# A two-layer hybrid model on one core: signal spectra ahead of the filter spectra, identity products in the waits of routing and combination

## The chip, the cores and the metric

The kernel runs on one core of a Trainium2 chip. The metric is the device time of one execution in microseconds (us); lower is better. All arithmetic is float32. The engines are named as the profile names them: PE is TensorE (PEld its weight loads), DVE is VectorE, ACT is ScalarE, POOL is GpSimd, SP is SyncE, which here only issues DMAs.

## The reference, cut to what matters

Two layers over 528 tokens (16 meta tokens and 512) of width 1024. Layer 0 is an attention mixer, layer 1 a mixer of a long convolution and a short one; each is followed by a mixture of 32 experts, of which each token takes two. The mixer of layer 1 and the experts are what the change touches:

```python
def fft_long_conv(z, k_freq, bias):
    zf = jnp.fft.rfft(z32, n=2 * L, axis=1)
    y = jnp.fft.irfft(zf * k_freq[None], n=2 * L, axis=1)[:, :L]
    return (y + z32 * bias.astype(jnp.float32)).astype(z.dtype)

def hyena_conformer_mixer(...):
    p = y @ w_in
    v, *gates = jnp.split(depthwise_conv(hy_in, short_w, short_b), HY_ORDER + 1, axis=-1)
    k_freq = jnp.fft.rfft(hyena_filters(...), axis=0)
    z = v
    for o in range(HY_ORDER):                      # 2 orders
        z = gates[o] * fft_long_conv(z, k_freq[:, o], hy_bias[o])
    a, g = jnp.split(cf_in, 2, axis=-1)
    c = depthwise_conv(a * jax.nn.sigmoid(g), dw_w, dw_b)
    c = jax.nn.silu(layernorm(c, ln_g, ln_b))      # the conformer branch
    return jnp.concatenate([z, c], axis=-1) @ w_out
```

`hierarchical_moe` picks a group by softmax over 4 groups, two of its 8 experts, and adds their gated outputs.

## The kernel before, in words

The program is a row of blocks. Within a block every engine runs its own list in the order written, held together by semaphores; between two blocks all engines meet. Nothing is scheduled automatically: the order of the code is the order of the work. The blocks, with their start in the trace: attention layer (0 us), its output projection (310), experts of layer 0 (388), combination and next norm (662), input projection and short convolutions of the mixer (694), the block of the long convolution (851), the output projection of its z half (1080.6), experts of layer 1 (1121), last combination (to 1445).

**The block of the long convolution** (L1937 to L2291) does the two Fourier convolutions by matrix products, and the conformer branch beside them. Names: `filters(o, t)` (L1970, products at L1980) makes chunk t of three of the filters of order o into PSUM banks 0 to 3; `fold_filters` (L2190) on DVE multiplies them by the decay `dec` into `tm` (L2203), forms sums and differences `uv` (L2210) and one half of `FS` (L2212), while POOL adds the other half of `FS` (L2166). `turn_z` (L1983) transposes the folded signal, ACT copies it to `zt`. `filter_spectrum` (L2011, products L2023, L2028, L2036, L2041) and `z_spectrum` (L2049, products L2059, L2065) multiply by the table `dft`; ACT scales the filter spectrum into `CD` (L2132). `multiply_spectra` (L2215) on DVE (L2229, L2232, L2234) and POOL (L2178) gives `product` for the spectra m = 0 to 4; `inverse` (L2069, products L2080) turns it back, `unfold` (L2240) adds and gates, `fold` (L1744) folds for the next order. The conformer branch: `channel_sums` (L1949, products L1952) for mean and variance, square root and Silu on ACT (L2145, L2149), reciprocal and scaling on DVE (L2272, L2274), `conformer_out` (L1955, eight jobs of four products L1960, banks 6 and 7) and `add_conformer` (L1964, L1968).

The order on PE before: mean, filters 0, transposes, variance, filters 1; then it waits for the Silu of the conformer branch; two of its eight jobs, filters 2, the other six jobs; then the filter spectrum of order 0, the z spectrum, and for each of four channel chunks the filters of order 1 and the inverse; then filter spectrum, transposes, z spectrum and four inverses of order 1. Every `fold_filters` after the first waits, before it touches `tm`, until POOL has read the previous `uv`:

```python
if n:
    dve.wait_ge(s_uv, 2 * n)
    dve.wait_ge(s_fs, 2 * n)
```

**Experts.** `route_phase` turns router logits into places on DVE, with a few small products of PE between (L504 to L520, then `bases` L633, `extras` L639). PE waits in this stage for the choices `M` (`s_M`), for the ranks (`s_mine`) and for the gathered rows of the first pair of experts. Then it turns the rows of a pair (L716), runs `hidden` (L724, L725) for one expert, turns the hidden rows (L734) and runs `output` (L742, L743) of the expert before. SP loads the weights of expert e + 6 into the slot that expert e frees: w1 and w3 after its `hidden`, w2 after its `output`. POOL gathers pairs 0 and 1, then scatters the token rows (L789), waits for all of these, and only then gathers pair 2 (L455), whose slot is rows of `xn`.

**Combination of layer 0** (`combine_phase`): POOL gathers the experts' outputs, DVE adds (L988) and scales (L187), PE transposes the scaled rows of five token tiles (L197), ACT and DVE copy them. The next block begins with the input projection (L1804).

## Time and profile before

| | us |
|---|---|
| median of 3 runs | 1437.99 |
| lowest and highest | 1437.68, 1452.5 |
| the profiled execution's own time | 1447.65 |
| its span, first to last instruction | 1445.50 |
| block of the long convolution, from 851.3 to 1080.3 | 229.0 |
| PE busy, share of the span | 1190.9 (82%) |
| PE weight loads busy | 764.2 |
| DVE busy | 561.7 (39%) |
| mean granted clock of PE | 0.923 of full |

All times of the trace are in microseconds from the start of the span. A timeline row gives start, duration, engine, line and operation, merged with its like neighbours; in brackets stands how long the engine idled before it and what ended that.
### The profile page before, as it was taken

To read this page: it belongs to the slowest core of one execution; us is meant where nothing else is said; L and a number is where in the kernel's file an instruction comes from. 1 tells how busy PE (TensorE), PEld (TensorE's weight loads), DVE (VectorE), ACT (ScalarE), POOL (GpSimd) and SP (SyncE) were. 2 spreads that over 40 slices of the span, in tenths; PEclk is the share of its full clock that TensorE was granted. 3 is DMA by queue.
4 is the path that set the end of the run, shared out by engine and by line. 5 is a ranking of instruction groups with operands and counts; after the bars stand their busy time and mean duration, and the time that the engine had idled before them with its cause. 6 is when DMAs were issued, how large, how long until landed. Compare 5 with 4: busy or idle time off the path is not lost. (4 is left out here: it accounts for less than half of the span.)

```text
span 1445.5 us, 16249 instructions
## 1 busy us (share of the span) xinstructions
PE 1190.9 (82%) x6394; PEld 764.2 (53%) x6394; DVE 561.7 (39%) x1062; ACT 270.5 (19%) x510; POOL 215.4 (15%) x264
## 2 busy tenths in 40 slices
PE   6999888779779998772899987978889689977770
PEld 5784566445445555441688863334355445544530
DVE  2401486542321211114468986068153412211114
ACT  3000455421111111002221132200202101110001
POOL 1110120200042121113000002022010322211102
PEclk9999899889879999996799998989999699999995
DMA  7300039536268999975322310000029789999955
GB/s 264 108 15 0 12 98 318 187 145 254 115 249 344 418 418 417 419 326 201 108 73 73 113 63 0 0 0 1 1 84 384 268 337 418 418 417 418 405 201 197
DMA packets 73593, 299.48 MB, mean 207 GB/s; under 512 B 30013, under 2 KB 30525, under 8 KB 47208
## 3 DMA queue, kind: packets, MB, share of 16 engines
q1 hardware_dynamic: 58728, 272.36, 48.8%
q0 software_dynamic: 14464, 25.49, 4.9%
q8 instruction: 55, 0.90, 0.3%
q10 hardware_dynamic: 320, 0.52, 0.2%
q14 instruction: 26, 0.21, 0.0%
HBM read 291.27 MB, written 48.96 MB: 235 GB/s over the span
## 5 line engine op out<-in xcount | busy, mean ns | idle before, releaser
L724 PE MATMUL ps<-m_w,m_xgT 128*64 128x256 f32 x1056 | 250.3, 392 | 47.4 <-DMA m_w<-in_moe_w 43.1
L725 PE MATMUL ps<-m_w,m_xgT 128*64 128x256 f32 x1056 | 251.0, 393 | 0.0
L724 PEld LDWEIGHTS ps<-m_w,m_xgT 128*64 128x64 f32 x1056 | 147.0, 142 | 144.3 <-issue 86.4
L1804 PE MATMUL ps<-yT_c,c_w 128*128 128x264 f32 x640 | 148.0, 396 | 0.6 <-PEq L957 0.6
L725 PEld LDWEIGHTS ps<-m_w,m_xgT 128*64 128x64 f32 x1056 | 147.2, 142 | 0.0
L742 PE MATMUL ps<-m_w,m_hT 128*64 128x512 f32 x264 | 129.1, 612 | 16.9 <-issue 15.5
L1804 PEld LDWEIGHTS ps<-yT_c,c_w 128*128 128x128 f32 x640 | 125.0, 196 | 23.7 <-issue 1.8
L743 PE MATMUL ps<-m_w,m_hT 128*64 128x512 f32 x264 | 130.2, 617 | 0.0
L800 POOL DMA_INDIRECT ys_rows<-rows,m_y_rows x64 | 63.6, 994 | 368.1 <-DVE rows L772 367.5
L768 DVE COPY m_hT<-ps 128x128 f32<-128x128 f32 x66 | 19.2, 291 | 249.2 <-PE ps L734 249.2
L772 DVE COPY rows<-ps 128x512 f32<-128x512 f32 x66 | 45.7, 692 | 146.6 <-PE ps L743 146.6
L755 ACT ACTIVATE m_sg<-ps 64x256 f32<-64x256 f32 x66 | 24.8, 375 | 389.0 <-PE ps L725 389.0
L1852 DVE SCALAR_TENSOR_TENSOR cc<-glu,cf_w,cc 128x528 f32<-128x528 f32 x120 | 82.6, 761 | 0.0
L1122 PE MATMUL ps<-yT_a,a_w 128*128 128x264 f32 (+2 forms) x352 | 80.4, 392 | 0.6 <-PEq L253 0.6
L1122 PEld LDWEIGHTS ps<-yT_a,a_w 128*128 128x128 f32 x352 | 67.9, 193 | 12.7 <-issue 1.1
L742 PEld LDWEIGHTS ps<-m_w,m_hT 128*64 128x64 f32 x264 | 31.3, 138 | 61.6 <-issue 58.5
L342 PE MATMUL ps<-qkT,mT 128*128 128x512 f32 x128 | 58.2, 609 | 3.8 <-DVE h L368 3.8
L176 ACT ACTIVATE rows<-h 128x1024 f32<-128x1024 f32 (+1 forms) x23 | 24.3, 1055 | 170.3 <-DVE h L2340 74.6
L197 PE MATMUL ps<-ident,rows 128*128 128x128 f32 (+1 forms) x80 | 16.6, 377 | 41.5 <-DVE rows L187 41.5
L751 ACT COPY m_xgT<-ps 128x1024 f32<-128x1024 f32 (+1 forms) x34 | 33.6, 987 | 87.1 <-PE ps L716 81.6
L2080 PE MATMUL ps<-idft,product 128*128 128x265 f32 x160 | 38.3, 398 | 3.9 <-DVE product L2234 3.9
L342 PEld LDWEIGHTS ps<-qkT,mT 128*128 128x128 f32 x128 | 24.3, 196 | 32.4 <-issue 27.6
(343 smaller groups left out, 1679.5 us busy)
## 6 DMA issues: line engine op xcount, KB each, us to landing
m_w<-in_moe_w SPq DMA_DIRECT2D x198, 1024.0 KB, 24.6
ys_rows<-in_zeros SPq DMA_DIRECT2D x24, 512.0 KB, 23.5
c_w<-in_wc SPq DMA_DIRECT2D x20, 512.0 KB, 3.5
a_w<-in_wa SPq DMA_DIRECT2D x13, 512.0 KB, 5.2
xs_rows<-in_zeros SPq DMA_DIRECT2D x8, 512.0 KB, 7.7
qkT<-in_a_w_out SPq DMA_DIRECT2D x8, 512.0 KB, 23.6
xt_rows<-rows SPq DMA_DIRECT2D x8, 512.0 KB, 3.1
h<-in_x SPq DMA_DIRECT2D x4, 512.0 KB, 5.8
```

The source lines that it names most:

```text
L342: last = pe.matmul(ps[:, j % OUT_BANKS, :], x[:, k, cols(i - 1)], w, start=k == 0, stop=k == KC - 1)
L724: pe.matmul(ps[C, bank, 0:HID], x[:, c, :], w1[r][:, c, :], start=c == 0, stop=c == KC - 1)
L725: last = pe.matmul(ps[UP, bank, 0:HID], x[:, c, :], w3[r][:, c, :], start=c == 0, stop=c == KC - 1)
L742: pe.matmul(ps[C, 5, :], hT[:, c, :], w2[r][:, c, 0:512], start=c == 0, stop=c == 1)
L743: last = pe.matmul(ps[UP, 5, :], hT[:, c, :], w2[r][:, c, 512:D], start=c == 0, stop=c == 1)
L751: act.copy(xgT[:, n % 2, :, columns], xT_banks[:, :, columns]).then_inc(s_txc, 1)
L772: dve.tensor_copy(yb[:, u, :], ps[:, 5, :]).then_inc(s_yd, 1)
L800: pool.indirect_dma_start(ys_halves, bass.IndirectOffsetOnAxis(idy[:, e:e + 1], 0), yb[:, e % 2, :], None, bounds_check=2 * SLOTS - 1, oob ...
L1122: last = pe.matmul(ps[:, 2 * s + n, 0:at.stop - at.start], wr[:, w, c, :], yT[:, c, at], start=c == 0, stop=c == KC - 1)
L1804: last = pe.matmul(ps[:, 2 * s + n, 0:HT], wr[:, j % R, c, :], yT[:, c, n * HT:(n + 1) * HT], start=c == 0, stop=c == KC - 1)
L1852: ins = dve.scalar_tensor_tensor(out=cc[:, c, :], in0=x, scalar=cw[:, c, k:k + 1], in1=cc[:, c, :], op0=ALU.mult, op1=ALU.add)
L2080: last = pe.matmul(ps[:, 4 + 2 * (c % 2) + g, 0:FL], product[:, 2 * m + g, c * P:(c + 1) * P], idft[:, 2 * m + g, :], start=m == 0, stop=m ...
```

## The change

It does four things.

1. In the block of the long convolution, PE makes all three filter chunks of order 0 in a row, then the z spectrum of m = 0 and 1 (banks 4 to 7), then the filter spectrum (banks 0 to 3 in both orders), then the z spectrum of m = 2 and 3, the channel sums of the variance, and the z spectrum of m = 4. DVE folds the three chunks in a row, only then subtracts the mean and squares, multiplies the spectra 0 and 1, forms the variance, and multiplies 2 to 4.
2. The rest of the conformer branch goes behind: root on ACT after the first `scale_spectrum`; reciprocal and scaling on DVE after the last unfold of order 0; Silu after the transposes of order 1; the eight jobs of the output product between and behind the inverses of order 1, in the banks 2, 3, 0, 1 by turns. Its weights are loaded into `FS` once `FS` is no longer read, the weights of the z half of the output into `dft` and `w3`.
3. In `fold_filters` the wait for POOL's sum (`s_fs`) stands behind the product with the decay, ahead of the sums.
4. `keep_busy(pe, count, bank)` issues products of the identity with itself (128 x 128 by 512 columns) whose result nobody reads: in `route_phase` 5 ahead of the wait for `M`, 1 ahead of the wait for `mine`, 3 after `bases`, and in the combination of layer 0 8 ahead of the first tile and 2 ahead of each later one.

```diff
+        def keep_busy(pe, count, bank):
+            for _ in range(count):
+                pe.matmul(ps[:, bank, :], ident[:, :], ident[:, :].unsqueeze(1).to_broadcast([P, 4, P]), start=True, stop=True)
...
+                keep_busy(pe, 5, SPARE_BANK)
                 pe.wait_ge(s_M, 1)
...
                 last.then_inc(s_nt, 1)
+                keep_busy(pe, 1, SPARE_BANK)
                 pe.wait_ge(s_mine, 1)
...
                         bases(pe)
+                        keep_busy(pe, 3, SPARE_BANK)
                         turn_pair(pe, 0)
...
+                                keep_busy(pe, 2 if t else 8, 2 * t % 8)
                                 turn_rows(pe, t, t, xn, 2 * t % 8)
...
-                        for k in range(HYC):
-                            sp.dma_start(wo_cc[:, k, :], A["c_w_out"][(HYC + k) * P:(HYC + k + 1) * P, :]).then_inc(s_wc, 16)
                         sp.dma_start(lg[:, :, :], A["ln_gb"]).then_inc(s_lng, 16)
...
+                        sp.wait_ge(s_sp, 6)
+                        for k in range(HYC):
+                            sp.dma_start(wo_cc[:, k, :], A["c_w_out"][(HYC + k) * P:(HYC + k + 1) * P, :]).then_inc(s_wc, 16)
...
                         turn_z(pe, 0)
+                        filters(pe, 0, 1)
+                        filters(pe, 0, 2)
+                        pe.wait_ge(s_tables, 16 * 6)
+                        pe.wait_ge(s_mu, 1)
+                        z_spectrum(pe, 0, (0, 1))
+                        pe.wait_ge(s_zero, 1)
+                        filter_spectrum(pe, 0)
+                        z_spectrum(pe, 0, (2, 3))
+                        pe.wait_ge(s_cx, 2)
                         pe.wait_ge(s_sq, 1)
                         channel_sums(pe, sq, s_s2)
-                        filters(pe, 0, 1)
-                        pe.wait_ge(s_wc, 16 * HYC)
                         pe.wait_ge(s_ms, 1)
-                        pe.wait_ge(s_out, HYC)
-                        for j in range(2):
-                            conformer_out(pe, j)
-                        filters(pe, 0, 2)
-                        for j in range(2, JOBS):
-                            conformer_out(pe, j)
...
-                        filter_spectrum(pe, 0)
-                        z_spectrum(pe, 0)
+                        z_spectrum(pe, 0, (4,))
...
+                        pe.wait_ge(s_wc, 16 * HYC)
+                        pe.wait_ge(s_out, HYC)
+                        pe.wait_ge(s_cx, FC + 2)
                         for c in range(HYC):
+                            if c < HYC - 1:
+                                conformer_out(pe, 2 * c)
+                                conformer_out(pe, 2 * c + 1)
                             inverse(pe, 1, c)
+                        conformer_out(pe, JOBS - 2)
+                        conformer_out(pe, JOBS - 1)
...
                         if n:
                             dve.wait_ge(s_uv, 2 * n)
-                            dve.wait_ge(s_fs, 2 * n)
...
+                        if n:
+                            dve.wait_ge(s_fs, 2 * n)
                         for k, op in enumerate((ALU.add, ALU.subtract)):
...
+                        for t in range(FT):
+                            fold_filters(dve, 0, t)
+                        dve.wait_ge(s_fs, 2 * FT)
...
-                        fold_filters(dve, 0, 0)
+                        multiply_spectra(dve, 0, range(0, 2))
                         dve.wait_ge(s_s2, 1)
                         dve.tensor_scalar(halves(mu), pair(3), 1.0 / HYW, EPS, ALU.mult, ALU.add).then_inc(s_ms, 1)
...
+                        multiply_spectra(dve, 0, range(2, FC))
```

PE at the start of the block of the long convolution, before. L1980 are filter chunks, L1994 transposes, L1952 channel sums, L1960 the conformer's jobs, L2023 the filter spectrum:

```order
L1952 MATMUL ps<-cc,ones 128x264 x8
L1980 MATMUL ps<-w3f,hidf 128x512 x4
L1994 MATMUL ps<-ident,z_folded 128x128 x16
L1994 MATMUL ps<-ident,h 128x128 x4
L1952 MATMUL ps<-CD,ones 128x264 x8
L1980 MATMUL ps<-w3f,hidf 128x512 x4
L1960 MATMUL ps<-product,cc 128x512 x8
L1980 MATMUL ps<-w3f,hidf_tail 128x512 x4
L1960 MATMUL ps<-product,cc 128x512 x24
L2023 MATMUL ps<-FS,dft 128x512 x8
```

The same place after the change, where L1962 is channel sums, L1993 filter chunks, L2007 transposes, L2070 and L2076 the z spectrum, L2034 the filter spectrum:

```order
L1962 MATMUL ps<-cc,ones 128x264 x8
L1993 MATMUL ps<-w3f,hidf 128x512 x4
L2007 MATMUL ps<-ident,z_folded 128x128 x16
L2007 MATMUL ps<-ident,h 128x128 x4
L1993 MATMUL ps<-w3f,hidf 128x512 x4
L1993 MATMUL ps<-w3f,hidf_tail 128x512 x4
L2070 MATMUL ps<-zt,dft 128x512 x8
L2076 MATMUL ps<-h,dft_tail 128x512 x4
L2034 MATMUL ps<-FS,dft 128x512 x8
```

The conformer's 32 products are gone from here, the third filter chunk follows the second directly, and a part of the z spectrum stands ahead of the filter spectrum.

PE at the end of the block, before, where L2059 and L2065 are the z spectrum, L2080 the inverses and L2321 the output projection of the next block:

```order
L2059 MATMUL ps<-zt,dft 64x512 x4
L2065 MATMUL ps<-h,dft_tail 64x512 x2
L2080 MATMUL ps<-idft,product 128x265 x40
L1937 UNCONDITIONAL_BRANCH
L2313 UNCONDITIONAL_BRANCH
L2321 MATMUL ps<-dft,hy 128x512 x2
```

And after, where L1973 are the conformer's jobs, L2093 the inverses and L2343 the output projection:

```order
L2070 MATMUL ps<-zt,dft 64x512 x4
L2076 MATMUL ps<-h,dft_tail 64x512 x2
L1973 MATMUL ps<-FS,cc 128x512 x8
L2093 MATMUL ps<-idft,product 128x265 x10
L1973 MATMUL ps<-FS,cc 128x512 x8
L2093 MATMUL ps<-idft,product 128x265 x10
L1973 MATMUL ps<-FS,cc 128x512 x8
L2093 MATMUL ps<-idft,product 128x265 x20
L1973 MATMUL ps<-FS,cc 128x512 x8
L1946 UNCONDITIONAL_BRANCH
L2335 UNCONDITIONAL_BRANCH
L2343 MATMUL ps<-dft,hy 128x512 x2
```

The 32 products now stand here, three groups of eight between the inverses and one behind them.

PE at the start of the experts' block of layer 1, after the change, where L247 are products of the identity and the others the small products of routing:

```order
L843 UNCONDITIONAL_BRANCH
L247 MATMUL ps<-ident 128x512 x5
L510 MATMUL ps<-m_xgT,later 128x160
L512 MATMUL ps<-m_xgT,ones 128x128
L512 MATMUL ps<-m_xgT,ones 128x96
L512 MATMUL ps<-m_xgT,ones 128x64
L512 MATMUL ps<-m_xgT,ones 128x32
L515 MATMUL ps<-ones,m_xgT 32x1 x5
L247 MATMUL ps<-ident 128x512
L523 MATMUL ps<-m_x_fresh 64x16 x16
L527 MATMUL ps<-m_xgT,ones 128x32 x5
```

Before the change the same rows stand there without those of L247.

## Rows read from the trace of the kernel before

**Rows 1.** The page, part 2: busy share in tenths of 40 slices of the span

```profile
DMA  7300039536268999975322310000029789999955
```

**Rows 2.** Timeline of PE, first order: start us, us, line, out<-in, count, idle before

```profile
851.28 3.80 PE L1952 MATMUL ps<-cc,ones 128*128 128x264 f32 x16 [3.43 <-PEq L1757]
...
865.02 3.60 PE L1980 MATMUL ps<-w3f,hidf 128*128 128x512 f32 x8
878.32 9.84 PE L1960 MATMUL ps<-product,cc 128*128 128x512 f32 x16 [9.70 <-ACT cc L2149]
...
891.43 20.80 PE L1960 MATMUL ps<-product,cc 128*128 128x512 f32 x48
913.16 7.11 PE L2023 MATMUL ps<-FS,dft 128*128 128x512 f32 x16 [0.93 <-issue]
...
935.49 7.11 PE L2059 MATMUL ps<-zt,dft 128*128 128x512 f32 x16 [1.47 <-ACT CD L2132]
...
964.20 6.13 PE L1980 MATMUL ps<-w3f,hidf 128*128 128x512 f32 x8 [7.82 <-DVE product L2234]
```

**Rows 3.** Timeline of DVE, the same stretch

```profile
860.53 2.28 DVE L2203 TENSOR_TENSOR tm<-ps,dec 128x2048 f32<-128x2048 f32 x1
...
868.21 0.70 DVE L2270 TENSOR_SCALAR CD<-ps 128x528 f32<-128x528 f32 x1
...
875.59 2.28 DVE L2203 TENSOR_TENSOR tm<-ps,dec 128x2048 f32<-128x2048 f32 x1
877.91 2.36 DVE L2210 TENSOR_TENSOR fil_uv<-tm 128x1024 f32<-128x1024 f32 x2
...
951.86 1.29 DVE L2229 TENSOR_TENSOR tm<-ps,CD 128x512 f32<-128x512 f32 x2 [1.00 <-PE ps L2065]
...
961.71 2.35 DVE L2234 TENSOR_TENSOR product<-tm 32x512 f32<-32x512 f32 x2
```

**Rows 4.** Timeline of POOL, the same stretch

```profile
880.35 3.38 POOL L2166 TENSOR_TENSOR FS<-fil_uv 128x1024 f32<-128x1024 f32 x1 [9.85 <-DVE fil_uv L2210]
```

**Rows 5.** Timeline of PE, second order and the start of the output projection

```profile
1000.59 10.16 PE L2023 MATMUL ps<-FS,dft 128*128 128x512 f32 x16 [3.29 <-POOL FS L2166]
...
1014.42 7.13 PE L2023 MATMUL ps<-FS,dft 128*128 128x512 f32 x16 [2.60 <-ACT CD L2132]
...
1024.01 3.63 PE L2036 MATMUL ps<-FS,dft 128*32 128x512 f32 x16 [1.38 <-ACT CD L2132]
...
1053.99 3.85 PE L2080 MATMUL ps<-idft,product 128*128 128x265 f32 x16
1061.79 16.04 PE L2080 MATMUL ps<-idft,product 128*128 128x265 f32 x64 [3.95 <-DVE product L2234]
1080.62 2.59 PE L2321 MATMUL ps<-dft,hy 128*128 128x512 f32 x4 [2.79 <-PEq L1937]
...
1085.83 1.88 PE L2321 MATMUL ps<-dft,hy 128*128 128x512 f32 x4
```

**Rows 6.** Windows: length, PE, PEld, DVE, ACT, POOL busy, PEclk, DMA share, GB/s

```profile
410.20:416.80 6.60, 6.46 (x32) 3.54 (x32) 0.00 (x0) 1.37 (x2) 5.07 (x6) 0.55 0.04 2
1127.40:1136.90 9.50, 8.00 (x66) 7.60 (x66) 4.98 (x18) 0.00 (x0) 1.64 (x2) 0.50 1.01 423
1143.90:1149.00 5.10, 5.05 (x33) 2.94 (x34) 0.00 (x0) 1.30 (x2) 3.88 (x5) 0.73 0.05 0
1150.00:1153.60 3.60, 3.60 (x34) 2.21 (x33) 0.00 (x0) 1.01 (x1) 0.33 (x1) 1.00 0.91 328
```

**Rows 7.** Timeline of PE, routing and first pairs of experts, second layer

```profile
1127.45 0.90 PE L504 MATMUL ps<-m_xgT,later 128*128 128x160 f32 x2 [6.83 <-DVE m_xgT L599]
...
1166.53 1.97 PE L716 MATMUL ps<-ident,rows 128*128 128x128 f32 x8 [6.32 <-DMA rows<-xt_rows,x_rows]
```

**Rows 8.** Timeline of POOL, the same stretch

```profile
1157.96 1.03 POOL L455 DMA_INDIRECT rows<-xt_rows,x_rows  x1 [7.64 <-DMA xs_rows<-rows,posx]
```

**Rows 9.** Timeline of PE, first products of the mixer projection

```profile
707.12 2.02 PE L1788 MATMUL ps<-feat,w1f 33*64 33x265 f32 x4 [3.17 <-DMA neg_time_tail<-in_neg_time]
```

146 lines of the change are left out of this document (72 added, 74 removed).

## The prediction

> **What bounds the kernel now.** I read the page first, then the timeline of PE block by block, then DVE and POOL where PE waits, then windows for the granted clock. The page's DMA row [rows 1] shows the two expert stages with 9s: there the weights bound the time. The block of the long convolution has 0 to 2 there: it is bound by the engines. In it PE has three losses. It idles 9.70 us for the conformer's Silu (line L1960 at 878.32), then runs 16 records in 9.84 us where 48 take 20.80, so it also pays 2.9 us at a low clock. It idles 7.82 us for the products of m = 4 (964.20), and 3.95 us for the same in order 1 [rows 2, 5]. An idle of 2.60 us (1014.42) is followed by 16 records in 7.13 us, an idle of 3.29 us (1000.59) by 16 in 10.16 us [rows 5]: so a wait of over some 3 us costs 3 us more. The reader should see that PE and DVE take turns here, so the sum has to be made along a chain and not from busy shares. Windows show routing at a granted clock of 0.50, the 1.2 GHz level, and the first expert of each layer mostly at it: 6.46 and 5.05 us busy where the second expert of layer 1 takes 3.60 at 1.00 [rows 6].
>
> **Part 1, first half of the block, to the first filters of order 1.** Before, from 851.28 to 964.20: 112.9 us [rows 2]. Now, along the chain. Channel sums 3.6 and filter chunk 0, 3.6: 858.5. DVE folds chunk 0 in 7.68 us (860.53 to 868.21) [rows 3]: 866.2. The product of chunk 1 takes 2.28: 868.5. Chunk 2 on PE can begin only here, because it writes the banks that this product reads. PE had the transposes and chunk 1 until about 864.9, so it idles 3.7 us: nearer to the 3.29 that cost a fall than to the 2.60 that did not. So chunk 2 takes 6.1 us, as at 964.20, and not 3.6 as at 865.02 [rows 2]: 874.7. DVE's product and sums, 2.28 + 2.36, and POOL's sum, 3.38 [rows 3, 4], end at 882.9. The z spectrum of m = 0 and 1 fills that wait: 8.2 us a pair (1014.42 to 1024.01 less the 1.38 idle) [rows 5]. So the filter spectrum starts at 883.0 in place of 913.16. It took 22.3 us to the z spectrum at 935.49 [rows 2]; now all its parts use banks 0 to 3, so it gets the two waits for ACT that order 1 has, 2.60 and 1.38 us [rows 5]: 26.3 us, to 909.3. The second pair of z, 8.2: 917.5. Here the change puts something in the way: channel sums, 3.8, and the variance, 0.7, stand ahead of the DVE products of m = 2 to 4, which took 12.2 us (951.86 to 964.06) [rows 2, 3]. That gives 934.3 and 934.4 for the filters of order 1, against 964.20: **-29.8 us** (-32.3 if the clock holds at chunk 2, and the same 7.8 us idle as before at the end). The moved wait for POOL is in this sum: with it ahead of the product, the product of chunk 1 would start with the end of POOL's sum, 3.38 after the sums of chunk 0, some 2 us later.
>
> **Part 2, from there to the first inverse of order 1.** Same lists, so 89.8 us again (964.20 to 1053.99). DVE gets 6.6 us more (reciprocal, four scalings, router scale), behind the last unfold and ahead of products that wait for the z spectrum; the filter spectrum of order 1 alone, 1000.59 to some 1028 [rows 5], covers them, and the Silu lies behind ACT's copies and before 1053.99. The conformer's weights, 2 MB, are asked for when the filter spectrum is done, 25 us ahead of their use, at an empty DMA [rows 1]. I take 0. If that cover went, PE would wait behind the z spectrum for the last Silu: 3 to 5 us; at the other end 0.
>
> **Part 3, the end.** Eight jobs of 3.44 us (48 records in 20.80) [rows 2] are 27.5; 80 records of inverses at about 0.23 (16 in 3.85 with the pipe's end) [rows 5] are 18; the last addition 0.7: 46.2 us against 26.3 (1053.99 to 1080.3): **+19.9**. The waits of 3.95 and of the last unfold lie beside them. The next block then starts without an idle of 2.79: its first two groups took 5.2 us (1080.62 to 1085.83), two of 1.88 take 3.8 [rows 5]: **-1.5**. The weights of the first four experts come beside that block and had landed before its end; they take a time that 1.5 us less does not uncover.
>
> Sum of the block: -11.4 us.
>
> **Part 4, identity products.** One is of the form of a filter product: 0.9 us at the high level (four in 3.60), up to 1.7 at the low. Five take 4.3 us of the 6.83 us for which PE waits for `M` [rows 7], and leave 2.5 idle, below the 2.60 that did no harm; if the clock is low they take up to 8.6 and delay by 1.8. The small products of routing, 8.0 us busy at 0.50 [rows 6], would halve; on the path of the places that is 3 us. Three more fill a part of the wait for the rows of pair 0. The first expert goes from 6.46 to 3.60 in layer 0 and from 5.05 in layer 1 [rows 6], its transposes from 1.97 [rows 7] to about half: -3.9 and -2.4. What counts for the end is when SP may ask for the weights of expert 6, since after that DMA is full, and that is the end of `hidden` of expert 0. Against it: PE stops again for pair 2, 6.32 us [rows 7], whose gather POOL issues only when the scatters have landed, 7.64 us after its last one [rows 8], behind those same weights; so that point moves with the first expert too. Bounds: layer 0 from +1.8 to -3.9, layer 1 from +1.8 to -2.4, and beyond that -6.3 if the scatters land ahead of the weights. I take -3.6 and -2.4: **-6.0**.
>
> The rows show the gather of pair 2 landing 8 us after its issue, while weights stream (its PE wait ends at 1166.5) [rows 7, 8]. The Trainium skill (DMA: Bandwidth & Descriptors, "Issuing engines are not separate DMA queues") says that transfers started by different engines run on the same 16 DMA engines and interleave. By that, an earlier gather of pair 0, issued while weights of experts 4 and 5 stream at 1.01, lands when these do, and routing's 3 us are worth nothing before the first expert; the trace agrees. The sum above therefore counts no gain of the gather itself; without the rule it would be 3 us a layer more.
>
> **In the combination** PE gets 8 products in an idle stretch and 2 ahead of each tile. Whatever PE wins, the next block's second job waits for constants by DMA at 707.12 after 3.17 us idle [rows 9]; PE would only wait longer. Bounds -0.6 (faster last transposes) to +0.9 (one product's length in the way of the last tile). I take 0.
>
> **The sum**: -11.4 - 6.0 = -17.4 on the profiled execution's 1447.65 (span 1445.50, some 2 us around it), 1430.3. The median is 0.9933 of it: **1420.7 us**, 1.2% faster. A measurement tells about 1% from no change.
>
> **Rivals.**
> - The kept products bring nothing, because the clock falls again in the wait for the rows of pair 0 or the landing of weights decides: only -11.4, 1426.7 us. For it: PE is still idle for 2 us and more in that wait, behind the three kept products. Against: the five products ahead of `M` fill the idle in which the clock fell before. 24%.
> - In layer 1 the scatters land before the weights of expert 6 are asked for: the last scatter ended at 1150.3 (1157.96 less 7.64) and expert 0 at about 1149.0 [rows 6, 8], and the scatters would now be 3 us earlier. The 6.32 goes too: -23.7, 1414.4 us. 13%.
> - Less in the block: the waits of 2.60 and 1.5 in the filter spectrum of order 0 each bring a fall of the clock, 3 us each, and routing gives 1: -6.4, 1431.6 us. The 2.60 survived once in the trace, by little. 11%.
> - Slower: one mechanism, the clock staying at its low level in order 0 from chunk 2 on. PE has 45 us of work from there to the channel sums, of which 2.5 are counted at low; all of it low costs 42 us more: +25 with part 4, about 1463 us. It decides from 17 us of low work on. Against: after each fall in the trace the records are fast again some 5 us of work later (after 1000.59 the next 16 take 7.13). 3%.
> - The change does not do what it says, that is, the early z spectrum waits for the table `dft`: the table is asked for in the block before, and the conformer's 2 MB that were loaded beside its end are asked for later now; its chance is in the third rival's.
>
> The Trainium skill (TensorE: Matmul & The Clock Gate, "What's actually happening") says that the number of slow products at a start differs between runs of one kernel. By that the falls I placed by comparing 3.7 with 3.29 and 2.60 may each come out the other way. No run here shows it; the range is not made from it.
>
> **How the numbers follow.** Forecast 49%, rivals 24, 13, 11, 3. Range: 1407 (the second rival with the clock held at chunk 2 as well and some more) to 1433 (the third rival and a little). The forecast spreads over 1415 to 1427, so some of it lies within 1% (above 1423.6): 0.49 x 0.85 + 0.13 + 0.24 x 0.2 = 0.60 faster, 0.03 slower, 0.37 within.
>
> **What would show it.** Block of the convolution about 219 us long in place of 229; filter spectrum starting 32 us after the block's start; an idle of 3.7 us before the third chunk; DVE's products of m = 2 behind the variance; at the end PE without idle; the next block's first groups at 1.88. In routing PEclk 1.00 around the ranks and in the first expert; the weights of expert 6 asked 2 to 4 us earlier after the block's start. Wrong if the conformer's jobs wait for Silu or for their weights, if the kept products delay `M`'s product, or if the time from expert 6's weights to the end changes.

## The result, and the profile after

The changed kernel takes 1436.93 us in the median of 20 executions (1431.38 to 1441.39). The kernel before, timed beside it 20 times, takes 1447.8 (1437.68 to 1455.99). The ratio is 0.9928, 95% interval 0.9907 to 0.9948: about 0.7% faster, where 1.2% was forecast, and the median lies above the range. The profiled execution after spans 1434.3 us, 11.2 less than before. Lines below are those of the changed kernel. In what follows a group of products is called warm where the clock granted to PE was at its 2.4 GHz level (1.00), and a fall is a stretch at the 1.2 GHz level (0.50) behind an idle time.

The block of the convolution on PE, timeline of the changed kernel (columns as in [rows 2]):

```profile
852.75 6.58 PE L1962 MATMUL ps<-cc,ones 128*128 128x264 f32 x16 [3.43 <-PEq L1767]
...
872.88 6.66 PE L1993 MATMUL ps<-w3f,hidf_tail 128*128 128x512 f32 x8 [3.58 <-DVE tm L2220]
879.38 7.03 PE L2070 MATMUL ps<-zt,dft 128*128 128x512 f32 x16
...
887.82 7.11 PE L2034 MATMUL ps<-FS,dft 128*128 128x512 f32 x16 [0.35 <-issue]
...
898.54 8.83 PE L2034 MATMUL ps<-FS,dft 128*128 128x512 f32 x16 [2.54 <-ACT CD L2151]
...
915.91 7.10 PE L2070 MATMUL ps<-zt,dft 128*128 128x512 f32 x16 [1.47 <-ACT CD L2151]
...
924.02 3.83 PE L1962 MATMUL ps<-dec_uv,ones 128*128 128x264 f32 x16
...
940.83 5.10 PE L1993 MATMUL ps<-w3f,hidf 128*128 128x512 f32 x8 [7.54 <-DVE product L2253]
...
976.15 7.13 PE L2034 MATMUL ps<-FS,dft 128*128 128x512 f32 x16 [1.58 <-POOL FS L2184]
...
1028.22 7.13 PE L1973 MATMUL ps<-FS,cc 128*128 128x512 f32 x16
...
1066.85 7.03 PE L1973 MATMUL ps<-FS,cc 128*128 128x512 f32 x16
1074.92 1.96 PE L2343 MATMUL ps<-dft,hy 128*128 128x512 f32 x4 [1.04 <-PEq L1946]
1076.71 1.88 PE L2343 MATMUL ps<-w3f,hy 128*128 128x512 f32 x4
```

Read it against [rows 2, 5]. The 9.70 us wait for the Silu is gone. The third chunk idles 3.58 and then runs slowly, as forecast. The filter spectrum starts 35.1 us after the block's start, not 31.7: the channel sums, the block's first work, take 6.58 us for the 16 records that took 3.80 before, behind the same 3.43 us idle (granted clock 0.56 from 852.50 to 859.20). The second pair of the filter spectrum takes 8.83 in place of 7.13, after 2.54 idle (granted clock 0.81 from 898.40 to 907.40). The filters of order 1 start 88.1 us into the block (83.1 forecast, 112.9 before); from there to the first job of the conformer it is 87.4 us, from the job to the next block 46.7. The two blocks' starts are 222.2 us apart, 229.3 before.

The start of the experts, first layer 0, then layer 1: the timelines of PE, SP (requests for weights; lines L432 and L433 are a first pair of matrices, L436 a second matrix) and POOL.

```profile
404.35 4.56 PE L247 MATMUL ps<-ident 128*128 128x512 f32 x6
408.74 1.05 PE L723 MATMUL ps<-ident,m_x_fresh 128*128 128x128 f32 x8
...
433.50 1.97 PE L723 MATMUL ps<-ident,rows 128*128 128x128 f32 x8 [7.67 <-DMA rows<-xt_rows,x_rows]
...
1134.19 1.38 PE L723 MATMUL ps<-ident,m_x_fresh 128*128 128x128 f32 x8
...
1157.97 1.97 PE L723 MATMUL ps<-ident,rows 128*128 128x128 f32 x8 [6.36 <-DMA rows<-xt_rows,x_rows]
```

```profile
1140.38 0.33 SPq L432 DMA_DIRECT2D m_w<-in_moe_w  x1
...
1147.81 0.33 SPq L436 DMA_DIRECT2D m_w<-in_moe_w  x1
1148.18 0.43 SPq L432 DMA_DIRECT2D m_w<-in_moe_w  x1
1148.65 0.43 SPq L433 DMA_DIRECT2D m_w<-in_moe_w  x1
```

```profile
1141.50 0.98 POOL L796 DMA_INDIRECT xs_rows<-rows,posx  x1 [0.30 <-issue]
1148.91 1.03 POOL L460 DMA_INDIRECT rows<-xt_rows,x_rows  x1 [6.43 <-DMA xs_rows<-rows,posx]
```

The first expert is warm in both layers: this is the view by windows of its products, beside [rows 6], where it had 6.46 and 5.05 us busy.

```profile
410.60:414.50 3.90, 3.61 (x33) 2.22 (x33) 0.08 (x1) 1.52 (x2) 2.98 (x4) 1.00 0.05 2
1136.50:1140.30 3.80, 3.64 (x33) 2.24 (x33) 0.00 (x0) 1.39 (x2) 2.88 (x4) 1.00 0.05 0
```

The weights of expert 6 are asked for earlier by it. The gather of pair 2, though, is issued only when the scatters have landed. In layer 1 that is at 1148.91, and by then SP has asked for the second matrix of expert 6 (1147.81) and for the first pair of expert 7 (1148.18 and 1148.65), 1 MB each. PE waits 7.67 and 6.36 us for the rows, where it waited 5.84 and 6.32 before. The 6.32 stands in [rows 7]; the 5.84 is this line of the kernel before:

```profile
434.00 1.97 PE L716 MATMUL ps<-ident,rows 128*128 128x128 f32 x8 [5.84 <-DMA rows<-xt_rows,x_rows]
```

In the combination PE is busy, but the last tile's transposes wait for two identity products, and the warm projections of the next block (7.36 us for 32 records, 10.21 before) only lengthen the wait for constants from 3.17 [rows 9] to 6.38:

```profile
690.01 1.16 PE L197 MATMUL ps<-ident,rows 128*128 128x128 f32 x8 [1.73 <-DVE rows L187]
691.01 1.88 PE L247 MATMUL ps<-ident 128*128 128x512 f32 x4
692.82 1.05 PE L197 MATMUL ps<-ident,rows 16*128 16x16 f32 x8
694.45 7.36 PE L1814 MATMUL ps<-yT_c,c_w 128*128 128x264 f32 x32 [0.58 <-PEq L965]
708.19 2.02 PE L1798 MATMUL ps<-feat,w1f 33*64 33x265 f32 x4 [6.38 <-DMA neg_time_tail<-in_neg_time]
```

The same place in the kernel before (the first row holds the transposes of the fourth and of the last tile):

```profile
690.08 3.08 PE L197 MATMUL ps<-ident,rows 128*128 128x128 f32 x16 [2.64 <-DVE rows L187]
693.74 10.21 PE L1804 MATMUL ps<-yT_c,c_w 128*128 128x264 f32 x32 [0.58 <-PEq L957]
```

### The profile page after: what moved, and what is told of

It reads as the page before. It is cut to its first block and busy times, and to the rows that moved or that the text cites. A ratio compares the mean times of both kernels' runs of the same rounds, so it can differ in the third digit from the quotient of the medians.

```text
span 1434.3 us, 16392 instructions
## 1 busy us (share of the span) xinstructions
PE 1215.9 (85%) x6462; PEld 768.6 (54%) x6462; DVE 561.1 (39%) x1062; ACT 270.6 (19%) x510; POOL 215.0 (15%) x264
## 5 line engine op out<-in xcount | busy, mean ns | idle before, releaser
L731 PE MATMUL ps<-m_w,m_xgT 128*64 128x256 f32 x1056 | 242.9, 384 | 49.9 <-DMA m_w<-in_moe_w 45.0
L732 PE MATMUL ps<-m_w,m_xgT 128*64 128x256 f32 x1056 | 243.8, 385 | 0.0
L731 PEld LDWEIGHTS ps<-m_w,m_xgT 128*64 128x64 f32 x1056 | 143.2, 138 | 143.3 <-issue 85.5
L732 PEld LDWEIGHTS ps<-m_w,m_xgT 128*64 128x64 f32 x1056 | 143.7, 139 | 0.0
L775 DVE COPY m_hT<-ps 128x128 f32<-128x128 f32 x66 | 19.2, 291 | 246.2 <-PE ps L741 246.2
L762 ACT ACTIVATE m_sg<-ps 64x256 f32<-64x256 f32 x66 | 24.8, 375 | 383.7 <-PE ps L732 383.7
L247 PE MATMUL ps<-ident 128*128 128x512 f32 x68 | 42.8, 780 | 9.4 <-PEq L784 8.7
L758 ACT COPY m_xgT<-ps 128x1024 f32<-128x1024 f32 (+1 forms) x34 | 33.6, 987 | 89.2 <-PE ps L723 83.1
L347 PEld LDWEIGHTS ps<-qkT,mT 128*128 128x128 f32 x128 | 24.8, 199 | 33.4 <-issue 28.7
L2070 PE MATMUL ps<-zt,dft 128*128 128x512 f32 (+1 forms) x80 | 35.7, 597 | 2.9 <-ACT CD L2151 1.5
```

Source lines behind the costliest of these rows:

```text
L247: pe.matmul(ps[:, bank, :], ident[:, :], ident[:, :].unsqueeze(1).to_broadcast([P, 4, P]), start=True, stop=True)
L347: last = pe.matmul(ps[:, j % OUT_BANKS, :], x[:, k, cols(i - 1)], w, start=k == 0, stop=k == KC - 1)
L731: pe.matmul(ps[C, bank, 0:HID], x[:, c, :], w1[r][:, c, :], start=c == 0, stop=c == KC - 1)
L732: last = pe.matmul(ps[UP, bank, 0:HID], x[:, c, :], w3[r][:, c, :], start=c == 0, stop=c == KC - 1)
L2070: pe.matmul(ps[0:r, z_bank(o, m) + g, :], dft[:, g, t, m * P:m * P + r], zt[t][:, g, :], start=t == 0, stop=False)
```

## The experiments

Executions of one kernel differ by 10 us and more here, and an interval of a ratio is 0.2 to 0.4% to either side. Part of that lies where no experiment changes anything: the last router product of layer 0, behind the same attention layer, ends between 388.0 and 395.3 us in the 16 profiles. So each experiment is read twice: as a ratio to the kernel before on the same chip, and by the stage that it touches, against the same stage in all other profiles.

### 1. The two halves of the change apart

The order of the convolution alone: the changed kernel with these four calls out.

```diff
-keep_busy(pe, 5, SPARE_BANK)
-keep_busy(pe, 1, SPARE_BANK)
-keep_busy(pe, 3, SPARE_BANK)
-keep_busy(pe, 2 if t else 8, 2 * t % 8)
```

> The reordered convolution alone, all identity products left out. Theory (the order of the convolution carries the gain, and the identity products give little in routing, 0.8 us at the end of layer 0's experts, and take it back in the combination, where the last transposes start 0.7 us later and the block after it another 0.8): block start to the next block's first product 222 us or less against 229.3 before, the time 8 to 10 us below before, ratio 0.993 to 0.9945; channel sums at the block's start 3.8 us, since the clock that ran low there is a thing of one execution; layer 0 up to that block as in before (851.3). Rival A (the identity products carry the 6 us that the prediction gave them): only some 5 us below before, ratio 0.9965. Rival B (the identity products cost more than they give): this is faster than the changed kernel, ratio 0.991 or less.

Measured: 1433.9 us against 1443.36, ratio 0.9929 (0.9904 to 0.9955). The block is 221.1 us, as the theory had it, and the ratio is that of the whole change. The channel sums are not 3.80 but 5.49, so that guess missed.

The identity products alone: the same four calls put into the kernel before.

> The identity products alone, in the kernel before. Theory: the first expert of each layer is fast (3.8 us where it had 6.5 and 5.1), but the three products behind the bases end 1.2 to 1.5 us after the rows of pair 0 have landed, the gather of pair 2 lands hardly earlier since the weights of expert 6 are asked for ahead of it, and the combination costs 0.7 to 1.5: ratio 0.998 to 1.000. The prediction's own sum: 6 us less, ratio 0.996. Rival B (they cost): 1.001 or more.

Measured: 1445.95 against 1443.36, ratio 1.0019 (0.9996 to 1.0042). The forecast's 0.996 lies outside the interval; in the median the identity products bring nothing that shows, and may cost. The gain that the ratios show is the order's. This profile shows something else too: its channel sums take 5.49 us in the old order of the block, and its next block starts warm after the same 2.80 us idle that left it slow before (the first two groups 3.51 us together, 5.21 in [rows 5]). Its expert stages do not fit the ratio: counted from the last router product to the last scatter of experts' rows, they take 266.5 and 270.5 us, where the profile of the kernel before has 268.8 and 273.2. This pair of profiles alone would have confirmed the prediction's -6.0; section 4 comes back to it.

### 2. Fewer identity products, and more where the block idles

Trimmed: two in place of three behind the bases, none in the combination.

```diff
-keep_busy(pe, 3, SPARE_BANK)
+keep_busy(pe, 2, SPARE_BANK)
-keep_busy(pe, 2 if t else 8, 2 * t % 8)
```

> The changed kernel with two identity products behind the bases in place of three, and none in the combination. Theory: the transposes of pair 0 start with the landing of the rows, 1.2 us earlier in each layer, and the projections behind the combination start 0.7 us earlier than with the products there: 2 to 4 us less than the changed kernel, ratio to before 0.990 to 0.992. Rival (the landing of gathers and weights sets the time there, whatever TensorE does): within 1 us of the changed kernel, 0.9928. Rival C (the products of the combination are needed for the projections behind them): the constants' wait of 3.2 us (6.4 in the changed kernel) hides them, so no loss either way.

Measured: ratio 0.9901 (0.9868 to 0.9935), where 0.990 to 0.992 was expected; the interval also holds the rival's 0.9928, so the two are not told apart. The transposes of pair 0 now wait 0.65 and 0.57 us for the rows instead of coming late, but the stages of experts do not end earlier for it.

Filled: three more behind the last projection, three ahead of filter chunk 2.

```diff
+pe.wait_ge(s_ea, HYC + 2 * (NHY - 4) + 1)
+keep_busy(pe, 3, 0)
...
 filters(pe, 0, 1)
+pe.wait_ge(s_mu, 1)
+keep_busy(pe, 3, 6)
 filters(pe, 0, 2)
...
-pe.wait_ge(s_mu, 1)
```

> The changed kernel with three more identity products behind the last projection (in the 3.43 us idle ahead of the channel sums) and three ahead of filter chunk 2 (in its 3.58 us idle). Theory (the falls of the granted clock are what is left of the shortfall in the block): channel sums 3.8 us where the changed kernel's profile has 6.58, chunk 2 of the filters 3.6 where it has 6.66, the filter spectrum starts 31 to 32 us after the block's start in place of 35.1; up to 5 us less, ratio to before 0.989 to 0.991. Rival (the products end later than the wait that they fill, or the clock falls somewhere behind them instead, as after the idle of 2.54 us in the filter spectrum): within 1 us of the changed kernel, 0.9928.

Measured: 0.9931 (0.9904 to 0.9958), the rival's number. Both falls are gone in its profile: channel sums 3.80, chunk 2 in 3.70, filter spectrum 29.3 us after the block's start. But the block is 219.2 us. That is 3.0 less than in the changed kernel's profile, and well inside the 214.8 to 222.3 of ten profiles whose block has the list without the fills; the falls came later instead (second pair of the filter spectrum 8.82 us in order 0, both pairs, 8.62 and 8.83, in order 1). So the fills do what they should at their place, and what they are worth for the block or the time is not shown.

### 3. The gather of pair 2 and the weights of expert 6

Up to here (before, changed and the four kernels above) the gather had been issued 1.1 to 2.6 us after the request for expert 6's second matrix in eleven of twelve starts, with a wait of 5.8 to 8.1 us on PE. The twelfth is layer 1 of the order alone: SP asks at 1142.01, the gather is issued at 1140.23, and the transposes do not wait.

```profile
1140.23 1.03 POOL L460 DMA_INDIRECT rows<-xt_rows,x_rows  x1 [5.37 <-DMA xs_rows<-rows,posx]
```

```profile
1145.74 1.16 PE L721 MATMUL ps<-ident,rows 128*128 128x128 f32 x8
```

First try, without identity products and with the trimmed ones (`first` is true for expert 6 alone):

```diff
 gather(pool, XBUF - 1, xg, s_x)
+pool.sem_inc(s_asked, 1)
...
 sp.wait_ge(s_y, before + 1)
+if first:
+    sp.wait_ge(s_asked, 1)
 ring.load_w2(sp, e, r)
```

> The reordered convolution without identity products, and in both expert stages one wait more: SyncE asks for the second matrix of expert 6 only when GpSimd has issued the gather of pair 2. Theory (in eleven of the twelve starts of an expert stage seen so far that gather was issued 0.7 to 2.4 us after the second matrix of expert 6 was asked for, and TensorE then waited 5.8 to 8.1 us; in the twelfth, layer 1 of the kernel without identity products, it was issued 1.8 us ahead and there was no wait): TensorE's wait for pair 2 falls below 3 us in both layers, the weights are asked for 1 to 3 us later, and each stage ends 3 to 5 us earlier from its request of expert 6's first matrices on: ratio to before 0.986 to 0.989, against 0.9929 for the same kernel without the wait. Rival (the weights' bytes alone set the end of the stage): the stage ends as late as before or by the 1 to 3 us later, ratio 0.993 to 0.996.

> The same wait in the kernel with the trimmed identity products (five, one and two in routing, none in the combination). Theory (identity products bring expert 0 forward by 2 to 3 us a layer, and only the wait for pair 2 took that back): 2 to 5 us below the kernel with the wait and no identity products, ratio to before 0.983 to 0.987. Rival (what expert 0 gains is no gain at all, since the scatters, which do not start earlier by it, hold the gather of pair 2): within 1 us of that kernel.

Measured: 0.9882 (0.985 to 0.9914) and 0.9889 (0.9846 to 0.9931). The first ratio lies in the theory's range, the second does not, and the profiles bear out neither: the second matrix is asked for 0.1 us ahead of the gather, and PE waits 6.2 to 7.5 us in three of the four starts. The edit did not make the order that it was meant to make, so these two say nothing for it. In the fourth start (layer 1 without identity products) the gather was 2.7 us ahead by itself, and again there is no wait. In its profile the first was helped by the clock: its block takes 214.8 us with the list of instructions for which the order alone took 221.1, with the channel sums at a granted clock of 1.00 behind 3.42 us idle.

Second try: SP waits until the rows have landed.

```diff
+if first:
+    sp.wait_ge(s_x[XBUF - 1], gathered[XBUF - 1] + 16)
 ring.load_w2(sp, e, r)
```

> The reordered convolution without identity products; SyncE asks for the second matrix of expert 6 only when the rows of pair 2 have landed (the wait on GpSimd's issue had let the weights go 0.1 us ahead of the gather, and TensorE waited 6.2 to 7.5 us as before). Theory (the gather is late only because 3 MB of weights go ahead of it): the rows land within 3.5 us of their gather's issue in both layers, TensorE waits under 2.5 us for them where it waited 6 to 8, the first matrix pair of expert 7 is asked for 2 to 5 us later, and the last rows of a stage are written 264 to 267 us after the last router product in layer 0 (267.3 and 268.8 without identity products so far) and 267 to 269 in layer 1 (267.2 to 273.2); ratio to before 0.988 to 0.991, spread of the times smaller. Rival (the weights asked for later are paid in full, since the stage is bound by them): 269 us and more in layer 0, ratio 0.993 to 0.996.

> The same wait with the trimmed identity products (five, one and two in routing). Theory (what identity products give to expert 0, 1.5 to 3 us a layer, is lost only in the race of the gather of pair 2 with the weights; with the race decided, it can reach the end of the stage): 1 to 3 us a layer less than the same kernel without them. Rival (the gather waits for scatters whose start the identity products do not move, so its landing, and the weights behind it, come at the same time): the stages end within 0.5 us of those without identity products, and the two ratios agree within their intervals.

Measured: 0.9883 (0.9847 to 0.9919) and 0.9885 (0.9859 to 0.991). PE waits 1.49 and 2.10 us in layer 0 and not at all in layer 1; here layer 0 of the first, POOL and PE:

```profile
431.05 1.03 POOL L460 DMA_INDIRECT rows<-xt_rows,x_rows  x1 [3.46 <-DMA xs_rows<-rows,posx]
```

```profile
434.51 1.16 PE L721 MATMUL ps<-ident,rows 128*128 128x128 f32 x8 [1.49 <-DMA rows<-xt_rows,x_rows]
```

The rows of layer 0 land 3.5 us after the issue, not 8 to 9. SP's list is in order, so with the second matrix of expert 6 the first pair of expert 7 is held back as well; asked for 2.5 to 5 us later, they are not paid for: the last rows of layer 0 are written 264.3 us after the last router product (266.8 to 268.8 without the edit and without identity products), of layer 1 after 266.6, as in two profiles without the edit. In the whole time the edit does not show: 0.9883 stands beside 0.9882 of the first try, whose wait put nothing in order, and the interval of the order alone (0.9904 to 0.9955) overlaps with both. The times spread no less either, 1421.91 to 1437.97. Identity products add nothing that shows here: layer 0 ends at 265.5 with them, and the ratios are equal. Layer 1 is no test of it, as in this execution they did not bring the first expert forward (the first pair of expert 6 is asked for after 29.5 us, as without them).

### 4. Identity products in one layer only

```diff
+if L == 1:
+    keep_busy(pe, 5, SPARE_BANK)
-keep_busy(pe, 5, SPARE_BANK)
...
-keep_busy(pe, 2 if t else 8, 2 * t % 8)
```

The calls with 1 and 3 are treated alike; the other kernel has `L == 0`.

> The reordered convolution, and of the identity products only the nine of layer 1's routing. Theory (they bring expert 0 forward by 3 us, so that the weights of expert 6 are asked for 25.6 to 27.3 us behind the last router product in place of 29.4 to 29.5, into the scatters; the gather of pair 2 then comes behind the second matrix of expert 6 and TensorE waits 6 us for its rows): expert 6's first matrix asked at 26 to 27.5, pair 2 turned at 43.6 to 46.0 with a wait, last rows of layer 1 written at 269.5 to 272; 2 to 4 us slower than without identity products, ratio to before 0.9945 to 0.996. Rival (what was seen is chance of single executions): ratio 0.993 or less, pair 2 turned at 40.6 without a wait.

> The reordered convolution, and of the identity products only the nine of layer 0's routing. Theory (in layer 0 the gather of pair 2 is late with and without them, so there they can give what they gain of expert 0 less the overshoot into the transposes of pair 0): last rows of layer 0 at 266.0 to 267.1 where 267.3 to 268.8 stood without them, layer 1 as without identity products, pair 2 turned at 40.6 and last rows at 266.6; 1 to 2 us faster than without any, ratio to before 0.9915 to 0.9925, and 3 to 5 us faster than the kernel with those of layer 1. Rival: both layers alike, the two ratios within 0.001.

Measured: with those of layer 1, 0.9913 (0.9883 to 0.9943); with those of layer 0, 0.9897 (0.9863 to 0.9931). Both ratios lie outside what was expected, on the fast side. The profiles did what the theory said: with them in layer 1, pair 2 is turned at 43.6 and the last rows are written at 270.1; with those of layer 0, layer 1 has 40.7 and 266.6, and layer 0 ends at 265.6, 0.4 below the range. With them in layer 1, POOL and PE:

```profile
1151.95 1.03 POOL L460 DMA_INDIRECT rows<-xt_rows,x_rows  x1 [6.41 <-DMA xs_rows<-rows,posx]
```

```profile
1160.58 1.97 PE L725 MATMUL ps<-ident,rows 128*128 128x128 f32 x8 [6.31 <-DMA rows<-xt_rows,x_rows]
```

and without them in layer 1:

```profile
1147.43 1.03 POOL L460 DMA_INDIRECT rows<-xt_rows,x_rows  x1 [3.36 <-DMA xs_rows<-rows,posx]
```

```profile
1155.01 1.16 PE L725 MATMUL ps<-ident,rows 128*128 128x128 f32 x8
```

In these two profiles the scatters land 6.41 us after the last one's issue when expert 6's first pair is asked for among them, 3.36 when it is asked for behind them; in all profiles of layer 1 it is 5.81 to 8.09 when it is asked for by 28.4 us after the last router product, and 1.95 to 5.37 when it is asked for at 29.4 or 29.5. Layer 1 of all profiles, in us after the last router product (L235), from the timelines of SP, POOL and PE; the last column is the last scatter of experts' rows:

| | first pair of expert 6 asked | gather of pair 2 issued | second matrix asked | pair 2 turned | last rows |
|---|---|---|---|---|---|
| before | 28.4 | 37.3 | 35.8 | 45.9 | 273.2 |
| no identity products in layer 1 (4 profiles: order alone, first wait, combination alone, layer 0 alone) | 29.5 | 31.7 to 35.1 | 36.9 to 37.0 | 40.6 to 40.7 | 266.6 to 269.4 |
| with them, no wait on SP (7 profiles, the kernel with identity products alone among them) | 25.6 to 27.3 | 34.6 to 36.6 | 33.1 to 34.7 | 43.6 to 46.0 | 269.5 to 271.9 |
| wait for the landed rows (3 profiles) | 29.4 to 29.5 | 31.1 to 35.0 | 39.4 to 39.5 | 40.6 to 40.7 | 266.6 |

So in the reordered kernels warm products of expert 0 turn a gather of layer 1 that came in time into one that does not, and the stage ends 3 us later in the mean (270.5 against 267.5; the ranges nearly touch, as the first try ended at 269.4 with its gather in time). What decides is when the weights are asked for, and not the identity products as such: the kernel before has none, its first expert ran at a granted clock of 0.73 in this profile, the request came after 28.4 us, the gather was late, and the stage ended last of all, at 273.2. Against that one profile the identity products gained 2.7 us (270.5). How often the kernel before wins the race in its other executions is not known. In layer 0 the gather is late either way, and its stage ends after 265.6 to 267.2 us with them (7 profiles), 266.8 to 268.8 without (4): 1.3 us less in the mean. The two ratios differ in the expected direction, by 0.0016, but their intervals overlap, and 0.9945 to 0.996 was expected of the first: how much of this shows in the median of many executions is not settled.

### 5. The combination's products alone

```diff
-keep_busy(pe, 5, SPARE_BANK)
-keep_busy(pe, 1, SPARE_BANK)
-keep_busy(pe, 3, SPARE_BANK)
```

> The reordered convolution and of the identity products only those of the combination. Theory (they cost: the first projection behind them starts 38.0 us after the last rows' scatter with them and 36.7 without, and the stage of projections is 157.8 us with them and 156.4 without, in the profiles so far): 2 to 3 us more than the kernel without identity products, ratio to before 0.9945 to 0.995. Rival (only the 0.7 us ahead of the last transposes is real, the rest is chance): ratio within 0.001 of 0.9929, first projection 37.2 to 37.5 us after the last scatter.

Measured: 0.9915 (0.9895 to 0.9935); the expected loss is not there, and the rival's 0.9929 was not met either. What each profile shows is small: from the fourth tile's transposes to the first projection 4.44 us with them (690.01 to 694.45), 3.66 without (690.08 to 693.74 in the kernel before). The first projection comes 37.7 us after the last scatter here; over all profiles it is 37.7 in the mean of the six with these products and 36.9 in the mean of the ten without. So they cost 0.8 us up to there. Behind it, to the block of the convolution, the means are 157.9 and 156.4, with single profiles from 153.9 to 158.7: that is not told from chance.

### 6. Two edges of the convolution's order

The fold's wait for POOL put back ahead of the product:

```diff
 if n:
+    dve.wait_ge(s_fs, 2 * n)
     dve.wait_ge(s_uv, 2 * n)
...
-if n:
-    dve.wait_ge(s_fs, 2 * n)
```

> The changed kernel with the fold's wait for GpSimd's sums put back ahead of the product with the decay. Theory (as the prediction counted): the product of filter chunk 1 starts with the end of GpSimd's sum, some 2 us later, chunk 2 and all behind it too, and the filter spectrum of order 1 waits as before, 3.3 us instead of 1.6: 2 to 4 us more than the changed kernel, ratio to before 0.9945 to 0.9955. Rival (TensorE's z spectrum of m = 0 and 1 covers it, since VectorE's fold of chunk 2 and TensorE end within 0.4 us of each other): in order 0 less than 1 us, in all under 2 us, ratio 0.9935.

Measured: 0.9948 (0.9921 to 0.9974), in the theory's range and 0.0020 above the changed kernel, with intervals that overlap.

```profile
873.80 5.43 PE L1993 MATMUL ps<-w3f,hidf_tail 128*128 128x512 f32 x8 [6.07 <-DVE tm L2221]
...
974.69 7.13 PE L2034 MATMUL ps<-FS,dft 128*128 128x512 f32 x16 [1.60 <-POOL FS L2184]
```

Chunk 2 idles 6.07 us where it idled 3.58. From chunk 1 to the filter spectrum it is 23.9 us, or 22.2 with chunk 2 at its fast 3.70; without the edit the same count gives 19.2. So the moved wait is worth 3.0 us in order 0 and nothing in order 1, where the filter spectrum waits 1.60 us as in the changed kernel, and not the 3.3 that was expected.

All five products of DVE ahead of the variance, z of m = 4 in bank 4; on PE the wait for the variance stands behind the second filter chunk of order 1:

```diff
-multiply_spectra(dve, 0, range(0, 2))
+multiply_spectra(dve, 0, range(0, FC))
 dve.wait_ge(s_s2, 1)
 dve.tensor_scalar(halves(mu), pair(3), 1.0 / HYW, EPS, ALU.mult, ALU.add).then_inc(s_ms, 1)
-multiply_spectra(dve, 0, range(2, FC))
```

> The changed kernel, with VectorE's products of all five m ahead of the variance (TensorE's second channel sums go on in banks 6 and 7, the z spectrum of m = 4 is put in bank 4). Theory (the variance stands in the way, 3.8 of channel sums and 0.7 of the operation itself, as the prediction counted): first filters of order 1 start 3.5 to 4.5 us earlier after the second pair of the z spectrum (24.9 us behind its start in the changed kernel), and the block is as much shorter: ratio to before 0.9895 to 0.991. Rival (the z spectrum of m = 4 or GpSimd's cross sums decide there, so VectorE would only wait elsewhere): 24 us or more stay, ratio 0.9928.

Measured: 0.9917 (0.9885 to 0.9949), between the two expectations and not told from the changed kernel; its block takes 219.3 us.

```profile
916.88 7.10 PE L2070 MATMUL ps<-zt,dft 128*128 128x512 f32 x16 [1.47 <-ACT CD L2152]
...
938.62 6.75 PE L1993 MATMUL ps<-w3f,hidf 128*128 128x512 f32 x8 [5.22 <-DVE product L2254]
```

From the second pair of z to the filters of order 1 it is 21.7 us, 24.9 in the changed kernel: the variance stood in the way for 3.2 us, not the 4.5 counted, since the products of m = 4 now wait 1.35 us for their z:

```profile
933.45 1.28 DVE L2249 TENSOR_TENSOR tm<-ps,CD 64x512 f32<-64x512 f32 x2 [1.35 <-PE ps L2076]
```

### 7. What the runs point to, together

Reordered convolution, products ahead of the variance, the two fills of the block, no identity products in routing and combination, weights behind the rows of pair 2.

> What the runs point to, put together: the reordered convolution, VectorE's products ahead of the variance, three identity products behind the last projection and three ahead of filter chunk 2, none in routing and combination, and the weights behind the rows of pair 2. Theory: channel sums 3.8 and chunk 2 in 3.7, a block of 212 to 216 us, ratio to before 0.983 to 0.987. Rival (the falls only move to the next wait, 2.54 us in the filter spectrum): 217 us or more, ratio 0.988 to 0.991.

Measured: 1425.64 us against 1447.13, ratio 0.9855 (0.9832 to 0.9879), as its theory had it, and the only kernel whose interval lies wholly below the changed kernel's (0.9907 to 0.9948). Its block is 214.7 us. The list of the changed kernel reached 214.8 once by itself, so one profile does not say how much the edits of the block gave, and which of the edits the ratio comes from is not taken apart.

```profile
845.23 2.74 PE L247 MATMUL ps<-ident 128*128 128x512 f32 x6
...
862.43 2.74 PE L247 MATMUL ps<-ident 128*128 128x512 f32 x6
866.17 3.70 PE L1993 MATMUL ps<-w3f,hidf_tail 128*128 128x512 f32 x8 [1.01 <-DVE tm L2222]
...
888.88 7.13 PE L2034 MATMUL ps<-FS,dft 128*128 128x512 f32 x16 [2.54 <-ACT CD L2153]
```

## Why the prediction was right or wrong

**The conversion to the median failed, and it made most of the miss.** The sum gave 1430.3 for the profiled execution and multiplied by 0.9933, since that execution lay 0.7% above the median of three. Over 20 executions the kernel before has 1447.8, close to the profiled 1447.65. Of the 16.2 us between 1420.7 and 1436.93, 9.6 are this factor. Three executions, two of which stood at the bottom of a spread of 18 us, said nothing of the middle. Of the other 6.6 us, Part 4 makes up 6.0, and the block the rest.

**Part 4, the identity products at -6.0, failed.** Each step up to SP's request came true: warm first expert (3.61 and 3.64 us), the weights of expert 6 asked for 3.4 and 1.2 us earlier by these profiles. What failed is the sentence that this point decides the end. The sum let the gather of pair 2 move with the first expert. It does not: it hangs on the scatters, which start 1.5 and 0.5 us earlier and not 3. Earlier weights fall among the scatters, and the second matrix of expert 6 and the first pair of expert 7, 3 MB, go ahead of the gather or with it. By the means of the profiles layer 0 gives 1.3 us, layer 1 takes 3, and the combination takes 0.8: an estimate of 2.5 us lost, and the kernel with the identity products alone has a ratio of 1.0019, 2.6 us. That agreement rests on the reordered kernels, where the race of layer 1 was won without identity products; the one profile of the kernel before lost it. So that the -6.0 is not there is shown by the ratios, and the mechanism by the profiles of the reordered kernels; how it adds up in the kernel before stays open. The rival "kept products bring nothing" (1426.7) came nearest, with the landing of weights that it named. The second rival named the race and had its sign wrong: in the reordered kernels the gather wins it without identity products and loses it with them.

The Trainium skill (DMA: Bandwidth & Descriptors, "Issuing engines are not separate DMA queues") says that what different engines start shares one set of DMA engines. The prediction applied it to the gather of pair 0, and there it held: in the trimmed kernel, where PE does wait for those rows, their transposes start 19.6 and 20.0 us after the last router product, 19.2 and 20.3 before. It bears as much on the gather of pair 2: 8 to 10 us from its issue to PE's start behind the 3 MB of weights, 3.5 ahead of them in the three profiles of layer 0 with the wait for landed rows.

**The combination at 0** was close: it costs some 0.8 us (0.78 at the last tile in one pair of profiles), near the upper bound of +0.9, and the wait for constants did what was forecast.

**The block at -11.4 was nearly right as a sum.** The order alone gives a ratio of 0.9929, some 10.3 us of 1443.36 with 3.7 to either side. The ten profiles whose block has the changed kernel's list average 220.1 us from start to start; the sum said 219.1 and an idle of 1 behind it. Its terms did less well:

- Part 1, -29.8, came as -24.8 in the profile after. The channel sums took 2.8 us more, the filter spectrum 28.1 in place of 26.3, both from a low clock that the sum did not have; chunk 2 was forecast at 6.1 behind 3.7 us idle and took 6.66 behind 3.58. Part 2 at 0 came as -2.4, by the clock again: the first pair of the filter spectrum took 7.13 in place of 10.16, the second 8.83 in place of 7.13, the first filters 5.10 in place of 6.13. That its wait for POOL is 1.58 us and no longer the 3.29 of [rows 5] gives nothing: the last filter chunk ahead of it ran slower by as much (lines below), and so it is in all 16 profiles, with the old order too: 3.27 to 3.29 us behind a chunk of 3.70, 1.57 to 1.61 behind one of 5.39 to 5.40. Part 3 is right: the last addition ends at 1074.6, 46.4 us after the first job, against 46.2.
- The -1.5 of the next block was no gain of the change: the kernel before with identity products starts it warm after 2.80 us idle. A saving had been read from a fall that this execution happened to have.
- The rule that the falls were placed by, "a wait of over some 3 us costs 3 us more", was read from two waits of order 1. The same [rows 2] that the sum used had the counterexample: 3.43 us idle, then 16 records in 3.80. In order 0 the wait of 2.54 was taken as harmless, because one of 2.60 had been. The third rival had it as a cost.
- The moved fold wait was put at some 2 us, and measured 3.0.

The last filter chunk of order 1, in the kernel before and then in the changed one:

```profile
984.64 3.70 PE L1980 MATMUL ps<-w3f,hidf_tail 128*128 128x512 f32 x8 [1.91 <-DVE tm L2203]
```

```profile
960.22 5.39 PE L1993 MATMUL ps<-w3f,hidf_tail 128*128 128x512 f32 x8 [1.89 <-DVE tm L2220]
```

## What to carry to other kernels

When a faster engine makes a request earlier, ask what that request now overtakes in a shared queue. Here a first expert that ended 1 to 4 us earlier put 3 MB of weights ahead of one small gather. A wait on the side of the large transfer (its weights 2.5 to 5 us later, at no cost) ended layer 0 at 264.3 to 265.5 us in three profiles, where the identity products ended it at 265.6 to 267.2; the medians do not resolve either. Fill a wait only with what ends before the awaited thing. And take the level of the time, and of every clock fall that a term rests on, from several executions: whether a profile shows a fall after 3 us idle is a matter of chance, and so is a term read from it.

## What the hardware did that was not expected

The same instructions behind the same idle time ran at either level of the clock. The 16 channel sums, behind an idle of 3.42 to 3.43 us, took 3.80 us in 5 of 14 profiles and 5.49 to 6.86 in the other nine; the granted clock was 1.00 in one of the five (the first try without identity products) and 0.56 in the changed kernel. Filter chunk 2, behind 3.58 to 3.59, took 3.70 in two of eleven and 5.08 to 6.69 in nine. The second pair of the filter spectrum, behind 2.54, took 7.13 in five of fourteen, and up to 10.16 in the rest. The Trainium skill (TensorE: Matmul & The Clock Gate, "What's actually happening") says that the number of slow products at a start differs from run to run; these profiles agree, and put a price on it: one block, the same list, 214.8 to 222.3 us. That is nearly as much as the change gained there, from 229.3 to 220.1 in the mean.
